# Hybrid attention block on 8 cores: order of the first loads, and sine tables worked out once and kept in DRAM

**Trace summary.** How to read it: one execution, slowest core, us unless ns; L and a number is a source line. 1 busy time by engine, 2 the same in 40 slices (tenths; PEclk the granted TensorE clock), 3 DMA queues, 4 the chain that set the end, 5 groups by cost and what they waited for, 6 DMA issues and landing times.

```text
span 2244.2 us, 39297 instructions; the slowest of 8 cores (2227.7 to 2244.2 us)
## 1 busy us (share of the span) xinstructions
PE 2092.5 (93%) x11810; PEld 1031.1 (46%) x11810; DVE 702.0 (31%) x1355; ACT 1481.1 (66%) x2186; POOL 326.2 (15%) x416
## 2 busy tenths in 40 slices
PE   3797998999999999999999999898999999999997
PEld 2354555455555455554443344444444444444443
DVE  2565655234444234333110002523231351111101
ACT  2665765797788898778899997777689341312121
POOL 3311300012000011000000002121120231222221
PEclk9899999999999999999999999999999999999999
DMA  7675886357755465443334979786746344020201
GB/s 158 164 211 154 220 191 163 105 142 171 184 143 142 107 146 151 124 121 91 98 97 125 199 163 201 186 198 162 198 120 169 93 141 169 29 75 20 76 1 57
DMA packets 164609, 306.48 MB, mean 137 GB/s; under 512 B 40603, under 2 KB 98870, under 8 KB 161462
## 3 DMA queue, kind: packets, MB, share of 16 engines
q1 hardware_dynamic: 154400, 273.50, 44.0%
q0 software_dynamic: 8800, 29.84, 8.5%
q10 hardware_dynamic: 1206, 0.63, 0.2%
HBM read 254.11 MB, written 88.01 MB: 152 GB/s over the span
## 4 chain that ended last, share of the span: by engine, by line
PE 83%; ACT 5%; DMA 4%; issue 3%; DVE 3%; POOL 1%; ACTq 0%; SPq 0%; DVEq 0%; POOLq 0%
PE sp L598 20%; PE oa L625 18%; PE sp L1417 6%; PE yb L1088 5%; PE sp L1483 4%; PE yb L896 4%; PE yb L888 4%; PE oa L1483 2%; ACT PT L609 2%; PE yb L1331 2%; PE yb L1483 2%; PE oa L1417 2%; PE yb L1417 2%; DMA rc<-ropec 2%; PE yb L1349 1%
## 5 line engine op out<-in xcount | busy, mean ns | idle before, releaser
L609 ACT ACTIVATE PT<-sp 128x1024 bf16<-128x1024 f32 (+1 forms) x1088 | 1029.5, 985 | 216.3 <-PE sp L598 120.0
L598 PE MATMUL sp<-QQ,KT 96*128 96x512 bf16 (+20 forms) x2560 | 648.9, 340 | 39.4 <-ACT PT L609 30.6
L625 PE MATMUL oa<-PT,VV 128*65 128x512 bf16 (+13 forms) x2560 | 637.3, 341 | 0.3 <-ACT PT L609 0.3
L598 PEld LDWEIGHTS sp<-QQ,KT 96*128 96x128 bf16 (+1 forms) x2560 | 204.3, 98 | 321.3 <-issue 222.6
L625 PEld LDWEIGHTS oa<-PT,VV 128*65 128x65 bf16 x2560 | 253.4, 112 | 205.2 <-issue 5.3
L1417 PE MATMUL sp<-h2T,wff 128*128 128x512 bf16 x640 | 142.2, 379 | 0.1
L1088 PE MATMUL yb<-hTo,wG 128*128 128x512 bf16 x512 | 135.9, 390 | 5.1 <-DVE eg L1092 4.1
L1092 DVE TENSOR_SCALAR eg<-yb,colb 128x512 f32<-128x512 f32 x64 | 47.8, 749 | 207.9 <-PE oa L625 82.7
L896 PE MATMUL yb<-wfv,hT 128*128 128x512 bf16 x432 | 107.6, 387 | 4.5 <-DVE kst L473 1.8
L605 PE MATMUL sp<-maskTs,ident 128*128 128x64 bf16 (+1 forms) x576 | 109.6, 190 | 0.0
L1420 ACT ACTIVATE rl<-sp 128x512 bf16<-128x512 f32 x80 | 47.6, 595 | 89.0 <-PE sp L1417 67.4
(11 more groups left out here) (311 smaller groups left out, 2405.2 us busy)
## 6 DMA issues: line engine op xcount, KB each, us to landing
xt<-xb SPq DMA_DIRECT2D x64, 512.0 KB
VV<-Vm SPq DMA_DIRECT2D x40, 520.0 KB
VV<-Vf SPq DMA_DIRECT2D x40, 520.0 KB
KT<-KTm SPq DMA_DIRECT2D x80, 256.0 KB
KT<-KTf SPq DMA_DIRECT2D x80, 256.0 KB
KT<-KR SPq DMA_DIRECT2D x80, 128.0 KB
Vf<-vst SPq DMA_DIRECT2D x16, 520.0 KB
Vm<-vmst SPq DMA_DIRECT2D x16, 520.0 KB
```

What stands on the lines that cost most here:

```text
L598: P.op("pe", lambda e: e.matmul(SP[sp][:, bi * 512 + off:bi * 512 + off + N], lhsT=KT[0:dk, ks, (kb % 16) * 128:(kb % 16 + 1) * 128], rhs= ...
L609: P.op("act", lambda e: e.activation(out=PT[:, pt_, 0:tot], in_=SP[sp][:, 0:tot], func=AF.Exp, scale=scale), st[0:len(grp)], [pttok], n=tot)
L625: P.op("pe", lambda e: e.matmul(OA[a][0:65, c0:c0 + N], lhsT=VV[:, vs, vo:vo + 65], rhs=PT[:, pt_, off:off + N], start=st_, stop=sp_), [pt ...
```

**Timings so far.**

- time, median of 3 runs: 2247.06 us (2243.12 to 2332.93)
- profiled execution, own time: 2245.74 us
- its span, slowest core: 2244.2 us (cores 2227.7 to 2244.2)
- TensorE busy: 2092.5 us, 93% of the span
- ScalarE busy: 1481.1 us, 66%
- VectorE busy: 702.0 us, 31%
- GpSimd busy: 326.2 us, 15%
- DMA: 306.48 MB moved, mean 137 GB/s
- TensorE busy, first four slices of 56 us, in tenths: 3, 7, 9, 7
- granted TensorE clock, mean of the cores: 0.978 to 0.983

**Task.**

```python
def rope(x, positions):
    half = x.shape[-1] // 2
    inv_freq = ROPE_THETA ** (-jnp.arange(half, dtype=jnp.float32) / half)
    ang = positions.astype(jnp.float32)[:, None, :, None] * inv_freq
    cos, sin = jnp.cos(ang), jnp.sin(ang)
    ...

h = rms_norm(x, ln_pre_mix[l])
z = jnp.einsum('bsd,de->bse', h, w_in[l]) + b_in[l]
(c_q, c_kv, k_r, fq, fk, fv, f_logit, ga_logit, gb_logit) = jnp.split(z, split_idx, axis=-1)
# mixer A: latent attention; queries and k_r go through rope
# mixer B: attention with a forget gate (cumulative log_sigmoid(f_logit)), no rope
# gated merge of the two, output projection, then a squared-ReLU MLP
```

**Patch.** Four things differ. The first tile of rows is issued on SyncE ahead of the gains, then the other three tiles. Positions and rotary constants are issued on ScalarE's queue ahead of the biases. Loads of key, value and up-projection weights and of two biases wait until a given tile of the first chunk has landed (`landed(t)`). And the rotary tables: the first one is worked out on VectorE as before, with a shorter sequence in other scratch memory (the weight buffer of the gates, which is loaded later); the other four are worked out in one go on GpSimd during chunk 0, take one Sin of 2048 elements per partition on ScalarE, and are stored to DRAM, from where they are loaded when needed. Loads of the gate weights wait for that.

```diff
@@ -680,8 +680,6 @@
         xn_ring = Ring(2)
         hT = sbY("hT", [128, 2, 8, 512], BF16)
         hT_toks = [[Tok() for _ in range(4)] for _ in range(2)]
-        gbcA, t_gbcA = load_gains(sbY, "gbcA", [0])
-
         hTo = sbY("hTo", [128, 8, 512], BF16)
         t_hTo = Tok()
         tilesA, normed = {}, {}
@@ -691,6 +689,16 @@
             k, tk = xt_ring.next()
             P.dma("sp", lambda e: e.dma_start(out=xt[:, k, :], in_=xb[r0 + t * 128:r0 + (t + 1) * 128, :]), [], [tk])
             tilesA[(p, t)] = (k, tk)
+
+        x_dma = []
+        for t in range(4):
+            sA_load(0, t)
+            x_dma.append(P.ins[-1])
+            if t == 0:
+                gbcA, t_gbcA = load_gains(sbY, "gbcA", [0])
+
+        def landed(t):
+            return [Tok([x_dma[t]])]
...
-        for t in range(4):
-            sA_load(0, t)
         wload(wC[:].rearrange("p a b -> p (a b)"), w_c_h.ap(), t_wC)
...
-        for m in range(4):
-            wload(wfk[:, m].rearrange("p a b -> p (a b)"), w_fk_h.ap()[m], t_wfk[m])
-        wload(wfv[:].rearrange("p a b -> p (a b)"), w_fv_h.ap(), t_wfv)
-        wload(wuk[:], w_uk_h.ap(), t_wuk)
-        wload(wuv[:], w_uv_h.ap(), t_wuv)
-        P.dma("act", lambda e: e.dma_start(out=b_fv[:], in_=bcast_rows(b_in_h, C_FV, 512)), [], [], [t_bfv])
-        P.dma("act", lambda e: e.dma_start(out=b_cq[:], in_=bcast_rows(b_in_h, C_CQ, 256)), [], [], [t_bcq])
...
+        P.dma("act", lambda e: e.dma_start(out=b_ckr[:, 0:160], in_=bcast_rows(b_in_h, C_CKV, 160)), [], [], [t_bckr])
+        P.dma("act", lambda e: e.dma_start(out=b_ckr[:, 160:168], in_=bcast_rows(b_in_h, C_F, 8)), [], [], [t_bckr])
+        for m in range(4):
+            wload(wfk[:, m].rearrange("p a b -> p (a b)"), w_fk_h.ap()[m], t_wfk[m], [] if m == 0 else landed(m))
+        wload(wuk[:], w_uk_h.ap(), t_wuk, landed(3))
+        wload(wfv[:].rearrange("p a b -> p (a b)"), w_fv_h.ap(), t_wfv, landed(3))
+        wload(wuv[:], w_uv_h.ap(), t_wuv, landed(3))
+        P.dma("act", lambda e: e.dma_start(out=b_fv[:], in_=bcast_rows(b_in_h, C_FV, 512)), landed(3), [], [t_bfv])
+        P.dma("act", lambda e: e.dma_start(out=b_cq[:], in_=bcast_rows(b_in_h, C_CQ, 256)), landed(3), [], [t_bcq])
...
 
-        def rope_piece(dst, tok_dst, n0):
-            ang, tq = eg[:, 0, 0:512], eg[:, 0, 512:1024]
-            ki = qtmp[:].rearrange("p a b c -> p (a b c)").bitcast(I32)
-            ta = eg_ring.toks[0]
-            a3 = ang.rearrange("p (n f) -> p n f", n=16)
+        MAGIC = 12582912.0
+        TAB = dscr("TAB", [4, 128, 512], F32).ap()
+        t_TAB = [Tok() for _ in range(4)]
+        big = wG[:].rearrange("p a b -> p (a b)")
+        tabs = big[:, 0:4096].bitcast(F32)
+        t_tabs = Tok()
+
+        def rope_angles(eng, dst, kq, tok_dst, first, n0):
+            a3 = dst.rearrange("p (n f) -> p n f", n=16)
             posb3 = bass.AP(posf, n0, [[80, 128], [1, 16], [0, 32]])
             invb3 = bass.AP(rc, 0, [[64, 128], [0, 16], [1, 32]])
             shb3 = bass.AP(rc, 32, [[64, 128], [0, 16], [1, 32]])
-            P.op("dve", lambda e: e.tensor_tensor(out=a3, in0=posb3, in1=invb3, op=ALU.mult), [t_pos, t_posf], [ta])
-            P.op("dve", lambda e: e.tensor_tensor(out=a3, in0=a3, in1=shb3, op=ALU.add), [ta], [ta])
-            P.op("dve", lambda e: e.tensor_scalar(out=tq, in0=ang, scalar1=float(1.0 / (2 * PI)), scalar2=None, op0=ALU.mult), [ta], [ta])
-            P.op("dve", lambda e: e.tensor_copy(out=ki, in_=tq), [ta], [t_qtmp])
-            P.op("dve", lambda e: e.tensor_copy(out=tq, in_=ki), [t_qtmp], [ta])
-            P.op("dve", lambda e: e.scalar_tensor_tensor(out=ang, in0=tq, scalar=float(-2 * PI), in1=ang, op0=ALU.mult, op1=ALU.add), [ta], [ta])
-            P.op("dve", lambda e: e.tensor_scalar(out=ang, in0=ang, scalar1=-PI, scalar2=PI, op0=ALU.max, op1=ALU.min), [ta], [ta])
-            P.op("act", lambda e: e.activation(out=dst, in_=a3, func=AF.Sin), [ta], [tok_dst])
+            w = Tok()
+            P.op(eng, lambda e: e.tensor_tensor(out=a3, in0=posb3, in1=invb3, op=ALU.mult), [t_pos, t_posf], [w], n=512)
+            P.op(eng, lambda e: e.tensor_tensor(out=a3, in0=a3, in1=shb3, op=ALU.add), [w], [w], n=512)
+            P.op(eng, lambda e: e.tensor_scalar(out=kq, in0=dst, scalar1=float(1.0 / (2 * PI)), scalar2=MAGIC, op0=ALU.mult, op1=ALU.add), [w], [w])
+            P.op(eng, lambda e: e.tensor_scalar(out=kq, in0=kq, scalar1=-MAGIC, scalar2=float(-2 * PI), op0=ALU.add, op1=ALU.mult), [w], [w])
+            P.op(eng, lambda e: e.tensor_tensor(out=dst, in0=dst, in1=kq, op=ALU.add), [w], [w], n=512)
+            P.op(eng, lambda e: e.tensor_scalar(out=dst, in0=dst, scalar1=-PI, scalar2=PI, op0=ALU.max, op1=ALU.min), [w],
+                 ([tok_dst] if first else []), ([] if first else [tok_dst]), n=512)
 
...
+        rope_angles("dve", csb[:, 0].rearrange("p n f -> p (n f)"), big[:, 4096:5120].bitcast(F32), t_csb[0], True, 0)
+        P.op("act", lambda e: e.activation(out=csb[:, 0], in_=csb[:, 0], func=AF.Sin), [t_csb[0]], [t_csb[0]], n=512)
+        sin0 = P.ins[-1]
         for t in range(4):
             sA_normA(0, t)
             sA_normB(0, t)
         for t in range(4):
             sA_load(1, t)
-        rope_piece(csb[:, 0], t_csb[0], 0)
-        MAGIC = 12582912.0
-
-        def rope_pool(dst, tok_dst, n0):
-            kq = eg[:, 0, 0:512].rearrange("p (n f) -> p n f", n=16)
-            ta = eg_ring.toks[0]
-            posb3 = bass.AP(posf, n0, [[80, 128], [1, 16], [0, 32]])
-            invb3 = bass.AP(rc, 0, [[64, 128], [0, 16], [1, 32]])
-            shb3 = bass.AP(rc, 32, [[64, 128], [0, 16], [1, 32]])
-            P.op("pool", lambda e: e.tensor_tensor(out=dst, in0=posb3, in1=invb3, op=ALU.mult), [t_pos, t_posf], [tok_dst], n=512)
-            P.op("pool", lambda e: e.tensor_tensor(out=dst, in0=dst, in1=shb3, op=ALU.add), [tok_dst], [tok_dst], n=512)
-            P.op("pool", lambda e: e.tensor_scalar(out=kq, in0=dst, scalar1=float(1.0 / (2 * PI)), scalar2=MAGIC, op0=ALU.mult, op1=ALU.add), [tok_dst], [ta], n=512)
-            P.op("pool", lambda e: e.tensor_scalar(out=kq, in0=kq, scalar1=-MAGIC, scalar2=float(-2 * PI), op0=ALU.add, op1=ALU.mult), [ta], [ta], n=512)
-            P.op("pool", lambda e: e.tensor_tensor(out=dst, in0=dst, in1=kq, op=ALU.add), [ta, tok_dst], [tok_dst], n=512)
-            P.op("pool", lambda e: e.tensor_scalar(out=dst, in0=dst, scalar1=-PI, scalar2=PI, op0=ALU.max, op1=ALU.min), [tok_dst], [tok_dst], n=512)
+        def rope_tables():
+            for k in range(4):
+                rope_angles("pool", tabs[:, k * 512:(k + 1) * 512], big[:, 5120 + k * 1024:6144 + k * 1024].bitcast(F32), t_tabs, k == 0, 16 * (k + 1))
+            P.op("act", lambda e: e.activation(out=tabs, in_=tabs, func=AF.Sin), [t_tabs], [t_tabs], n=2048)
+            for k in range(4):
+                P.dma("sp", lambda e: e.dma_start(out=TAB[k], in_=tabs[:, k * 512:(k + 1) * 512]), [t_tabs], [t_TAB[k]])
+            for tk_ in t_wG:
+                tk_.writers = [P.ins[-1 - k] for k in range(4)] + [sin0]
+                tk_.gen_deps = list(tk_.writers)
 
         def rope_next(k):
-            rope_pool(csb[:, k % 2], t_csb[k % 2], 16 * k)
-            P.op("act", lambda e: e.activation(out=csb[:, k % 2], in_=csb[:, k % 2], func=AF.Sin), [t_csb[k % 2]], [t_csb[k % 2]], n=512)
+            P.dma("sp", lambda e: e.dma_start(out=csb[:, k % 2].rearrange("p n f -> p (n f)"), in_=TAB[k - 1]), [t_TAB[k - 1]], [t_csb[k % 2]])
 
         def rope_own():
-            rope_pool(cso[:], t_cso, 64)
-            P.op("act", lambda e: e.activation(out=cso[:], in_=cso[:], func=AF.Sin), [t_cso], [t_cso], n=512)
+            P.dma("sp", lambda e: e.dma_start(out=cso[:].rearrange("p n f -> p (n f)"), in_=TAB[3]), [t_TAB[3]], [t_cso])
 
...
                 elif p >= 8:
                     out.append((0.0, lambda: emit_pref(pref2, 1)))
+            if p == 0:
+                out.insert(len(slots[0]) + 3, (0.0, rope_tables))
             if p == 1:
                 out.append((0.0, rope_own))
             if r == 2 and k < 3:
```

More of the change, by code:

```diff
@@ L783, in build_program @@
         P.op("dve", lambda e: e.tensor_copy(out=posf[:], in_=posi[:]), [t_pos], [t_posf], n=80)
+        r_ = 0
+        colv = []
+        for _, h_, off, C_ in col_specs:
+            P.dma("act", lambda e: e.dma_start(out=rowt[r_:r_ + C_, :], in_=bass.AP(h_, off, [[128, C_], [1, 128]])), [], [], [t_rowt])
+            colv.append((r_, C_))
+            r_ += C_
+        nrow = r_
+        P.dma("act", lambda e: e.dma_start(out=b_ckr[:, 0:160], in_=bcast_rows(b_in_h, C_CKV, 160)), [], [], [t_bckr])
[7 more added lines that the diff above has]
+        P.dma("act", lambda e: e.dma_start(out=b_cq[:], in_=bcast_rows(b_in_h, C_CQ, 256)), landed(3), [], [t_bcq])
         yp, _, ytk = ynext()
```

**Estimate beforehand.** The prediction took TensorE's waits in the first 80 us, for loads and then tables, as what the change acts on. Chunk 0 about 30 us sooner, 8 given back, 1 or 2 won later: 2247 - 23 = 2224 us, between 2206 and 2243.

**After the run.** Faster: a run takes 0.61% less time than it did.

The changed kernel takes 2231.95 us (median of 6 runs) against 2244.64 us before (median of 6, the three ahead of the prediction among them): 0.9939 of the time before, 95% interval 0.992 to 0.9958. That is 12.7 us or 0.6%, inside 2%. The spans of the eight cores of the profiled runs fall from 2227.7–2244.2 us to 2209.0–2228.9 us.

A forecast was written before the change was run, and what follows sets the result against it.

The forecast's parts named there:

- TensorE's busy share behind the first 80 us at 93%: Behind the first 80 us of the 2244.2 us span TensorE is busy 93% of the time and little is touched.
- the loads would bring about 15 us: Start of the kernel: with tiles and constants loaded first, projections run on without the gap, about 15 us earlier.
- The fourth tile was estimated at 18 us: Chunk 0's fourth tile lands at 18 us instead of 27.5, with about 3.1 MB ahead at some 190 GB/s.
- another 10 us for the tables: Chunk 0: tables end near 50 us; if ScalarE reaches the one Sin no earlier, another 10 us go.
- about 30: End of chunk 0: it could come about 30 us sooner.
- 8 us as given back: Chunks 1 and 2: their loads and stores then take the DMA time, so 8 us of the gain are lost.
- 1 or 2 us for later tables: Later rotary tables, behind the start: 1 or 2 us won.
- The way to the other side: Sin placed before its tables are done: ScalarE stands some 30 us instead of 10, weights come late, 2258 us.

**Why the forecast had the direction and not the size.**

The main cause of the measured outcome: 72 KB of positions and rotary constants are no longer behind the biases in ScalarE's queue. With that alone moved to the front, the kernel took 2230.52 us, 0.9939 of the time before; the whole change took 2231.95 us, 0.9939 too. The rest of the change brought little on top of it, and the whole load order with the constants issued behind the first biases took 1.0008 of the time before (0.9997 to 1.0018).

**The path.** In the kernel before, TensorE has two long waits between 30 and 75 us: 9.22 us for a result of VectorE, which had stood for the constants until they landed at 42.8 us, and 7.11 us behind a Sin of the rotary tables on ScalarE (timeline of TensorE):

```profile
49.43 0.27 PE L968 MATMUL sp<-ident,ckn 128*128 128x128 bf16 x1 [9.22 <-DVE ckn L921]
...
72.27 0.59 PE L993 MATMUL sp<-ckvT,wuk 128*128 128x512 bf16 x1 [7.11 <-ACT stat L459]
```

On the eight cores the first is 9.1 to 12.9 us and the second 5.3 to 7.1 us. With the constants first and nothing else, the first wait is gone and the second is down to 4.0 us on every core:

```profile
61.91 0.58 PE L993 MATMUL sp<-ckvT,wuk 128*128 128x512 bf16 x1 [4.02 <-ACT stat L459]
```

The two savings, about 8.4 and 3.1 us in the profiled cores, come near the 11.9 us by which chunk 0 then stores its values sooner. With the whole load order and the old tables neither wait is left (the longest on any core is 3.6 us), and chunk 0 is 13.0 us sooner. With the tables alone the first wait stays (9.0 us in the profiled core) and the second is gone, and chunk 0 is 3.6 us sooner. So both waits hang from the late constants: VectorE stood for them itself, and the tables on GpSimd, with a Sin and two table loads on ScalarE behind each, began late for the same reason. The end of the second table load behind the last such Sin came at 70.9 us (69.62 + 1.28) before and at 60.5 us (59.26 + 1.28) with the constants first.

One run sets a limit to this. With the whole load order and the constants issued behind the first biases, they had landed by 24.3 us and no engine stood for them, VectorE's wait was gone, and still chunk 0 was only 1.3 us sooner and no time was won: the tables stood later in the scheduler's order, and TensorE waited up to 7.3 us for a norm behind a Sin. So it is not the landing alone but also where the scheduler then puts the tables; no run parts the two.

**Point by point.**

- The forecast put TensorE's busy share behind the first 80 us at 93%; that is the share of the whole span, and behind 80 us it is 95%. Nothing else in it rests on this.
- The forecast said that the loads would bring about 15 us. Right in size: the load order alone brought 13 us at chunk 0 and 14 us of time (0.9936). The reason given, tiles ahead of the weights as well as constants ahead of the biases, was half right. The constants alone brought 11.9 us at chunk 0 and the same time within the noise. The fourth tile was estimated at 18 us; it had landed by 22.2 us, when a weight load that waits for it was issued, its first pass on ScalarE began at 24.06 us, and it was scaled at 31.97 us, against a first pass at 27.47 us before and a scaling at 30.1 us. No gain from the tiles' new order is shown.
- The forecast added another 10 us for the tables, since ScalarE stood before a Sin until 69 us. This is the step that failed. ScalarE's idle time before that Sin's table load was 3.15 us, and TensorE's wait behind it 7.11 us. The tables alone, with the old load order, brought 0.2% (2239.87 us, ratio 0.9982, interval 0.997 to 0.9994) and 3.6 us at chunk 0; on top of the load order chunk 0 was 3 us later (72.1 against 69.2 us). The late Sin was no second price beside the late constants: with the load order alone TensorE no longer waited behind it, so the tables had nothing left to win there, and the Sin of the first table now came ahead of the fourth tile's scaling, for which TensorE waited 5.58 us in the profiled core (4.92 us before).
- The forecast's parts do not add up: 15 us and 10 us are 25, and it counted "about 30" for chunk 0. No term and no run shows the other 5 us. Measured at chunk 0: 10.0 us.
- It counted 8 us as given back to DMA time in chunks 1 and 2. In the profiled runs the lead moved between 6.9 and 12.9 us from chunk 0 (10.0 us) to chunk 7 (7.7 us) without a trend, and the load order alone, between 10.7 and 15.1 us on the way, had 13.0 us again at chunk 15. No loss to DMA is shown.
- It counted 1 or 2 us for later tables. In the profiled runs the lead grew by about 5 us between chunks 8 and 9 (10.5 us at chunk 8, 15.0 at chunk 9): there a Sin in the middle of the exponentials cost TensorE 2.8 us of waiting, and its clock was lower in those 10 us (mean 0.83, against 1.00 at the same place after). So this, and not the start, is where the tables pay: about 4 us of the time with the tables alone. With the first table written behind the norms, which left the order of work nearly as in the whole change, the kernel took 2227.63 us (2227.0 to 2229.0); the load order alone, run beside it on the same chip, took 2230.75 us (2230.2 to 2231.3).
- The way to the other side, a Sin placed ahead of its tables with ScalarE standing for 30 us, did not come: the large Sin ran at 73.18 us, and the trace shows no wait ahead of its table load.

The time fell inside the forecast's range partly by luck: 8 us were subtracted for a loss that is not shown, against 10 us for the tables at the start and 5 us without a source, which were not won.

**What stays open.** How much GpSimd's tables cost beside chunk 0: with that work replaced by one memset the kernel was slower (2239.17 us), with another order of everything. Whether the first table holds back chunk 0: written behind the norms, it stayed in the same place in the order. And how much of the gain is the constants' landing and how much the order that the scheduler makes from it.

**What to carry to other kernels.**

A few kilobytes that many engines start from go first in their queue: follow from a late load not only the engine that stands before it, but all that is worked out from it. Two waits that hang from one load are not two gains; take the earlier one away in thought, and see how much of the later is still there, before adding them. Where a list scheduler orders all engines, look in the trace for what an edit did to the order: here a run with work left out came out slower, one moved table stayed where it was, and loads written behind two others were issued ahead of them. Moving one load alone came nearest to a clean experiment, and it moved other work too.

**What the runs showed of the hardware.**

A Sin among exponentials costs ScalarE 3.2 us for 0.63 us of work, 1.28 us for each of two table loads, and TensorE's granted clock was lower in the 10 us with the 2.8 us wait (a mean of 0.83 in the profiled core, so part of them at 1.2 GHz; 1.00 in the 10 us before and behind).

One of VectorE's operations on 128 x 512 float32 took five times as long while GpSimd worked (timelines of VectorE and of GpSimd in the kernel after):

```profile
14.99 0.69 DVE L871 TENSOR_TENSOR csb<-posf,rc 128x512 f32<-128x512 f32 x1
...
23.75 3.45 DVE L875 TENSOR_TENSOR csb<-csb,wG 128x512 f32<-128x512 f32 x1
```

```profile
24.34 1.31 POOL L872 TENSOR_TENSOR wG<-wG,rc 128x512 f32<-128x512 f32 x1
25.57 1.07 POOL L871 TENSOR_TENSOR wG<-posf,rc 128x512 f32<-128x512 f32 x1
```

The add with GpSimd beside it took 3.45 us, where a multiply of the same shape with GpSimd idle took 0.69 us; it ended only behind GpSimd's second operation. The same add without GpSimd's table work (timeline of VectorE, the kernel with one memset in its place):

```profile
23.88 0.69 DVE L875 TENSOR_TENSOR csb<-csb,wG 128x512 f32<-128x512 f32 x1
```

The Trainium skill ("SBUF — State Buffer", section "SBUF: two separate sides") says that the two engines share a port pair by an exclusive lock: for a VectorE operation with two SBUF inputs against a GpSimd operation that reads SBUF, whichever starts first has the pair for its whole instruction, and the other is blocked. These rows agree with it in that the add stood until GpSimd's operations were done, and not in who came first: by its row the add began at 23.75 us, ahead of both, and yet stood through two.
